# Order of the exponential and the copy of transposed probabilities on ScalarE in a banded attention loop

### What is the reference?

```python
def chunk_band_attention(q, k, v, rel_table):       # 8 heads of 64, chunks of 64, 8 chunks to the left
    ...
    scores = jnp.einsum('bcqhd,bckhd->bhcqk', q, kb).astype(jnp.float32) * (HEAD_DIM ** -0.5)
    ...
    scores = scores + bias[None, :, None]
    scores = jnp.where(valid[None, None, :, None, :], scores, NEG_INF)
    p = jax.nn.softmax(scores, axis=-1).astype(v.dtype)
    o = jnp.einsum('bhcqk,bckhd->bcqhd', p, vb)
    return o.reshape(bsz, s, D_ATTN)
...
def reference(x, ...):
    h = layer_norm(x, ln_in_g, ln_in_b)
    mix = hybrid_mixer(h, ...)          # the attention beside a gated linear recurrence, one output projection
    h = layer_norm(ALPHA * h + mix, ln1_g[l], ln1_b[l])
    ffn = conv_gated_ffn(h, ...)
    return layer_norm(ALPHA * h + ffn, ln2_g[l], ln2_b[l])
```

### What was edited?

In each step of the loop ScalarE issues its two operations on the scores in the other order. No wait, no buffer and no other engine's order is changed.

```diff
             for u in range(ATT_STEPS + 1):
+                if u < NU:
+                    exponent(u)
                 if 0 <= u - TURN_LAG < NU:
                     split_high(u - TURN_LAG)
-                if u < NU:
-                    exponent(u)
                 if (h := out_at(u)) is not None:
```

### Where does the old version spend its time?

One profiled execution on the slowest core, in us unless ns is written; L12 is line 12 of the kernel. 1 busy time (PEld: TensorE's weight loads), 2 busy tenths in 40 slices (PEclk: granted clock), 3 DMA queues, 4 the chain that ended last, 5 costly groups with the idle time before them and its releaser, 6 DMA issues.

```text
span 570.9 us, 8624 instructions; the slowest of 8 cores (562.7 to 570.9 us)
## 1 busy us (share of the span) xinstructions
PE 520.6 (91%) x3175; PEld 471.7 (83%) x3175; DVE 424.6 (74%) x689; ACT 318.7 (56%) x495; POOL 208.6 (37%) x316
## 2 busy tenths in 40 slices
PE   1777999996999999999799899699999999999994
PEld 1666987786878899888699888599999999999993
DVE  5787899988676779811677545669888888888866
ACT  3577989986485577312576530064656546546520
POOL 1342647759261801930564311002331232232212
PEclk9787999998999999999999889989999999999998
DMA  7823080000002345140031181255666555555401
GB/s 220 251 91 111 1 271 25 1 1 2 1 1 84 130 123 174 43 142 9 7 106 38 49 247 36 86 182 188 204 204 214 187 185 185 184 185 185 148 2 73
DMA packets 18656, 65.30 MB, mean 114 GB/s; under 512 B 2211, under 2 KB 2739, under 8 KB 18614
## 3 DMA queue, kind: packets, MB, share of 16 engines
q1 hardware_dynamic: 18614, 64.75, 35.2%
HBM read 63.69 MB, written 1.05 MB: 113 GB/s over the span
## 4 chain that ended last, share of the span: by engine, by line
PE 68%; DVE 11%; ACT 8%; issue 5%; POOL 4%; DMA 3%; DVEq 0%; SPq 0%; POOLq 0%; ACTq 0%
PE pair L197 19%; PE pair L198 19%; PE pair L199 19%; PE pair L1665 5%; DMA raw<-in_weights 2%; PE pair L1608 2%; POOL state L642 1%; PE pair L1618 1%; DVE pair L1099 1%; ACT hT_hi L811 1%; ACT z L868 1%; DMA z<-in_x 1%; ACT pair L832 1%; POOL xc_lo L633 1%; PE pair L1475 1%
## 5 line engine op out<-in xcount | busy, mean ns | idle before, releaser
L197 PE MATMUL pair<-h1T_hi,ffn_hi 128*128 128x258 f32 x352 | 100.9, 287 | 0.5 <-DVE h1T_lo L1361 0.5
L198 PE MATMUL pair<-h1T_lo,ffn_hi 128*128 128x258 f32 x352 | 100.4, 285 | 0.0
L199 PE MATMUL pair<-h1T_hi,ffn_lo 128*128 128x258 f32 x352 | 100.3, 285 | 0.0
L802 ACT ACTIVATE ffn_hi<-raw 128x1024 fp32r<-128x1024 f32 x66 | 69.6, 1058 | 50.8 <-PE pair L199 30.3
L775 POOL TENSOR_SCALAR up<-up,cols 128x2 f32<-128x2 f32 x44 | 46.8, 1065 | 136.8 <-ACT up L1019 136.8
L1048 DVE TENSOR_TENSOR ffn_lo<-raw,ffn_hi 128x1024 fp32r<-128x1024 f32 x66 | 80.4, 1221 | 13.5 <-ACT ffn_hi L802 13.5
L197 PEld LDWEIGHTS pair<-h1T_hi,ffn_hi 128*128 128x128 f32 x352 | 67.4, 192 | 1.4 <-DVE h1T_lo L1361 0.6
L198 PEld LDWEIGHTS pair<-h1T_lo,ffn_hi 128*128 128x128 f32 x352 | 67.7, 192 | 0.8
L199 PEld LDWEIGHTS pair<-h1T_hi,ffn_lo 128*128 128x128 f32 x352 | 67.4, 191 | 0.0
L197 PE MATMUL pair<-hT_hi,wxl_hi 128*128 128x384 f32 (+2 forms) x160 | 59.4, 371 | 6.1 <-DVE xc L1099 2.4
L198 PE MATMUL pair<-hT_lo,wxl_hi 128*128 128x384 f32 (+2 forms) x160 | 58.5, 366 | 0.0
(11 more groups left out here) (229 smaller groups left out, 1356.9 us busy)
## 6 DMA issues: line engine op xcount, KB each, us to landing
raw<-in_weights SPq DMA_DIRECT2D x95, 512.0 KB, 4.3
z<-in_x SPq DMA_DIRECT2D x16, 512.0 KB, 7.9
gain<-in_ln_g SPq DMA_DIRECT2D x2, 512.0 KB, 5.8
shift<-in_ln_b SPq DMA_DIRECT2D x2, 512.0 KB, 6.6
gain<-in_ln_in_g SPq DMA_DIRECT2D x1, 512.0 KB, 10.0
shift<-in_ln_in_b SPq DMA_DIRECT2D x1, 512.0 KB, 11.7
b_out<-in_b_out SPq DMA_DIRECT2D x1, 512.0 KB, 4.9
near_a<-in_near SPq DMA_DIRECT2D x1, 512.0 KB, 4.8
```

Source lines behind the costliest of these rows:

```text
L197: pe.matmul(out, w_hi, x_hi, start=start, stop=False)
L198: pe.matmul(out, w_hi, x_lo, start=False, stop=False)
L199: return pe.matmul(out, w_lo, x_hi, start=False, stop=stop)
L802: nc.scalar.activation(hi, raw[:, j % RAW_SLOTS, :], ACT.Copy, scale=weight_scale(j)).then_inc(w_hi_done, 1)
```

### What were the times without the change?

| What | us |
|---|---|
| Median of 3 runs | 571.42 (569.37 to 573.54) |
| The profiled execution, its own time | 572.71 |
| Its span, slowest core | 570.9 |
| Spans of the eight cores | 562.7 to 570.9 |
| TensorE busy in the span | 520.6 (91%) |
| VectorE, ScalarE, GpSimd busy | 424.6, 318.7, 208.6 |
| Attention loop, first exponential to last product with the values | 274.9 to 329.3 |
| TensorE busy in 285 to 300, 300 to 315, 315 to 325 | 14.88, 14.55, 8.19 |
| Granted TensorE clock in 285 to 325, 325 to 330, 330 to 335 | 1.00, 0.50, 0.82 |

### What was expected?

The prediction took TensorE to bound the loop at 2.94 us a unit. It added 7.3 us over some 13 units and about 1.5 us at the start to 571.4 us: 571.4 + 8.8 = 580.2 us, between 576 and 585.5.

### Faster or slower?

New time over old: 1.014, so slower.

The kernel with the new order took 580.47 us (median of 4 runs, 577.09 to 610.77) against 571.04 us (median of 4 runs). The ratio is 1.014 (95% interval 1.010 to 1.018), which is 8 us more; it leaves out the run at 610.77 us, in which one die had a lower clock, and the other three runs have a median of 579.71 us.

What follows compares the result with a forecast made beforehand.

Steps and rivals of the forecast that it cites:

- That ScalarE and VectorE would stop overlapping: Attention loop: maximum, exponential, copy and low part become one ring with no overlap between the two engines.
- The length of a round: Loop, one unit: 3.32 us, or about 3.25 if the next activation overlaps the sum's reading; about 3.5 on average.
- that low part of the output: VectorE in the loop: the low part of the head's output adds 0.49 us to the ring in every second unit.
- The number of units: Whole loop: 0.56 us more in each of some 13 units, 7.3 us.
- The start: First units of the loop: about 1.5 us once, as a weight split stands between maximum and low part.
- No slack behind the loop: Feed-forward stage behind the loop: bound by TensorE, it has no slack that takes the loss back.
- The clock: Loop: TensorE busy for some 83%; if new gaps bring the clock's fall to 0.50 into it, kernel near 586 us.
- The strongest rival: Loop: exponential ends before the transposes of unit u-2, pace stays 2.94 us, kernel 571 us; within 1% got 0.12.

### Why was the prediction right, and which of its terms were not?

**Outcome and cause.** The kernel went from 571.0 to 580.5 us (ratio 1.014, interval 1.010 to 1.018, so 8 us with 5.9 to 10.1); 580.2 us was forecast, 8.8 us more than before. That 580.5 stands so close to 580.2 is luck, as the terms below show. The cause is a serial ring over VectorE and ScalarE. The change puts ScalarE's exponential of unit u ahead of its copy of the transposed probabilities of unit u-2. In the old order the exponential ran on ScalarE while VectorE took the low part of unit u-2, and the pace, 2.94 us a unit, was mostly TensorE's. With the exponential first, the copy waits for it, the low part for the copy, the next maximum for the low part and the next exponential for that maximum. These four operations no longer overlap: the round takes 3.16 us (or 3.55 and 3.95 where VectorE also has a low part of the output in it), the mean pace is 3.41 us, and the attention loop takes 60.0 us instead of 52.5. With VectorE's maximum cut to 64 of 640 columns and the new order kept, the loop took 51.7 us and the kernel 568.9; the same cut in the old order moved the loop by 0.6 us only. The loop here runs from the first exponential to the last copy of a head's output, on cores whose granted clock stayed at 1.00.

**That ScalarE and VectorE would stop overlapping.** Right in mechanism. In a plain round of the trace VectorE is idle for 1.55 us before the low part and ScalarE for 1.68 us before the exponential. After the change the copy never starts ahead of the exponential, though its transposes are done (at 301.23 us, with the copy at 301.95). The Trainium skill states that ScalarE, VectorE and GpSimd are strict FIFO ("Perfetto Trace Analysis", section "Tensor Engine Instruction"); the trace agrees.

**The length of a round.** Forecast were 3.25 to 3.32 us without the output's low part; it is 3.16 us. Most of that is the exponential with its sum, forecast at 0.88 us: the copy starts 0.79 us after the exponential, before the reading of the sum has ended. The other links are off by 0.03 us or less each. For that low part of the output 0.49 us was forecast in every second unit; it adds 0.39 us for even heads (309.80 to 313.35 from low part to low part, less 3.16) and 0.79 us for odd ones (316.51 to 320.46). Moved behind the next maximum in the new order, at the same work, it gave 2.5 us of loop back (57.5 us). On average the round takes 3.41 us where 3.5 was forecast.

**The number of units.** "Some 13 units at 0.56 us, 7.3 us" is the step that was mis-sized. Behind the start the ring sets eleven rounds (copy of unit 3 to copy of unit 14, 32.4 us before and 37.5 after), so 11 times 0.47, 5.2 us. The last two units have no exponential ahead of their copy and take 4.96 us from copy 14 to copy 16 in both, on cores at full clock.

**The start.** "About 1.5 us once, where a weight split stands between maximum and low part" was too small and had the wrong reason. The copy of unit 3 comes 2.33 us later (10.56 to 12.89 us after the first exponential). Of this, 1.7 us is there at the very first copy, that of the 16-row unit (2.76 to 4.44 us after the first exponential): its transposes were done, but it now stands behind the exponential of unit 2, which waits for its maximum. From there on the ring is at work, where TensorE was not the limit before. The weight split does not lengthen it: the round with one (288.90 to 292.07 on the slowest core, copy to copy) and the round without (285.73 to 288.90) both take 3.17 us, since the split falls into VectorE's wait. It was the old order that paid for the first split: there it ran from 282.24 to 283.79 us and held back a low part whose copy had ended at 282.81. The two misses are of opposite sign: 5.2 + 2.3 = 7.5 us where 8.8 us were forecast, so the total came out closer than its parts.

**No slack behind the loop.** Right by the profiles: from the last output copy to the end took 240.3 us before and 240.6 us after (medians over the cores).

**The clock.** The case set aside for a clock fall inside the loop, some 586 us, did not come: on the slowest core the clock stayed at 1.00 from 286 to 327 us, with TensorE busy for 87% of the time where 83% was forecast. In the profile after, the lower level (0.50, 1.2 GHz) came on no core before the copy of unit 14. Behind that copy it lengthened the loop of one core of eight before and of four after, by 0.2 to 2.1 us. In the profiles of the six other kernels it did so on one and four cores in the two with the old order, and on none to three in the rest, so the number does not follow the order and is no part of the cause. One core of the kernel before fell to the lower level near the loop's start (0.50 from 277 to 279 us) and took 53.3 us for its loop.

**The strongest rival,** that the earlier exponential would be over before the transposes and cost nothing, fails for the reason that the prediction gave: maximum and transposes both start from the same low part, so the exponential began within 0.1 us of the transposes' end (301.17 and 301.23) and the copy had to wait for all of it.

**What stays open.** With parts of the change the kernel's time moved by 1 to 2 us less than its loop did: loop +1.6 and kernel -0.2 us (interval -1.5 to +1.1) with the new order in the first five steps; +5.9 and +4.1 us (2.8 to 5.4) with the rest of it; +5.0 and +3.1 us with the output's low part moved. For the full change it was +7.5 and +8.0 us (5.9 to 10.1). The time is that of the slowest of eight cores. Over the same runs the span of the median core moved nearly as the loop did: by +1.5, +6.3, +4.7 and, for the full change, +7.9 us. What differs is how far the slowest core stands above the median one: 3.4 to 3.7 us in the kernel before, 1.6 to 1.9 us in the three kernels with parts of the change, 4.2 us in the three runs of the full change. Loops start up to 6 us apart and some cores fall to the lower clock behind unit 14; no run isolated which of these makes the difference.

### What carries over to other kernels?

Before two operations of an in-order engine are swapped, write down for each what it waits for and who waits for it, over one whole iteration and over all engines; if the chain comes back to its start without TensorE in it, its length is a lower bound of the pace, and that sum (3.16 us here) can be read from one unit of the trace. Put first what the other engine is waiting for, and put work that nobody in the ring waits for into the wait: the low part of the output, moved behind the maximum, was free there in all rounds but one and cost 0.4 to 0.8 us ahead of it. Putting the exponential first gained nothing here, as TensorE was waiting for the low part and not for the probabilities, and the price was paid by the copy that TensorE's one transposition buffer hangs on.

### What did the runs show of the hardware?

Operations on the upper 64 partitions did not overlap with their neighbours, while the same operations on the lower 64 did. VectorE, kernel after, slowest core; first an odd head (upper half, at 317.37), then an even one (lower half, at 324.37):

```profile
316.51 0.82 DVE L1329 TENSOR_TENSOR probsT_lo<-pair,probsT_hi 128x640 fp32r<-128x640 f32 x1 [1.55 <-ACT probsT_hi L978]
317.37 0.49 DVE L1344 SCALAR_TENSOR_TENSOR y_lo<-pair,cols,y_hi 64x258 fp32r<-64x258 f32 x1
317.89 0.16 DVE L1318 RECIPROCAL inv_total<-total 128x1 f32<-128x1 f32 x1
318.09 0.82 DVE L1312 TENSOR_REDUCE neg_max<-pair 128x1 f32<-128x640 f32 x1
...
323.63 0.82 DVE L1329 TENSOR_TENSOR probsT_lo<-pair,probsT_hi 128x640 fp32r<-128x640 f32 x1 [1.55 <-ACT probsT_hi L978]
324.37 0.47 DVE L1344 SCALAR_TENSOR_TENSOR y_lo<-pair,cols,y_hi 64x258 fp32r<-64x258 f32 x1
324.77 0.14 DVE L1318 RECIPROCAL inv_total<-total 128x1 f32<-128x1 f32 x1
324.84 0.79 DVE L1312 TENSOR_REDUCE neg_max<-pair 128x1 f32<-128x640 f32 x1
```

From low part to maximum it takes 1.58 us with the odd head (316.51 to 318.09) and 1.21 us with the even one (323.63 to 324.84). With the odd head the low part ends at 317.33 and the next operation starts at 317.37; with the even one it ends at 324.45 and the next has started at 324.37. The two lengths alternate with the heads through the whole loop; no run tells whether the partitions or something else that goes with the head is the reason.

The exponential of 640 columns, whose bias is read from a column, took 0.80 us, and the copy, which has none, 0.70 us; no run changed the bias alone. The Trainium skill gives 280 ns plus 0.833 ns a column with such a bias and 186 ns plus 0.833 ns without ("ScalarE: Activation LUTs", section "What ACT_TABLE_LOAD costs"), which makes an estimate of 0.81 and 0.72 us; the trace agrees. The sum over the row adds an instruction of 0.19 us behind the exponential. The copy starts 0.79 us after the exponential, where before the change the next activation started 0.61 us after a copy (306.31 to 306.92). Of these 0.18 us, 0.1 us is the longer exponential, which leaves some 0.1 us for the sum, as an estimate.
